# Second layer's MLP: the first two expansion chunks split by contraction halves, 512 features each, and both multiplied by the first token tile around the second tile's transposes

### What does this kernel compute?

```
y  = concat(mixers) @ w_out                                   # 256 x 1024
x  = x + ga1 * rmsnorm(y, g_post_mix)
hm = rmsnorm(x, g_pre_mlp) * (1 + sc2) + sh2                  # 256 x 1024
x  = x + ga2 * rmsnorm(square(relu(hm @ w_mlp1)) @ w_mlp2, g_post_mlp)   # 1024 -> 4096 -> 1024
```

### Which lines change?

Only the MLP of l = 1 changes, and in it the first group. The first two expansion chunks together still hold 1024 input features by 512 hidden ones, but U0 now holds the first 512 input features by all 512 hidden ones and U1 the other 512 input features. `first_pair` multiplies them with tokens stationary and 512 weight columns moving, both halves into one PSUM bank per token tile. Tile 0 takes U0 and half of U1 before tile 1's transposes and the rest of U1 after them; tile 1 then takes U0 and U1. `turn` copies 512 columns per tile, and eight transposes (`pair_turned`) in the middle of U2 replace the four before. `turn(0)` now stands behind tile 1's `features`; `turn(1)` waits until both chunks are done. Both halves of U1 are fed earlier on ScalarE and VectorE, and VectorE's last part of tile 0 (`features(0, (3,))`) moves behind tile 1's norm. In the first group the feeds of U2 and U3 both stand ahead of the ReLU of the pair, which waits for `pair_turned`. The first group stands outside the loop on both engines.

```diff
+def first_pair(k, pe, c, h, t, part, locals_):
+    w = {"hi": k.w_hi, "lo": k.w_lo}
+    chunk = c + part
+    for local in locals_:
+        kt = 4 * part + local
+        if t == 0 and local in (0, 2):
+            half_wait(k, pe, chunk, local // 2)
+        if kt % 2 == 0:
+            pe.wait_ge(k.s("h", "mlp1"), HF_PARTS * t + kt // 2 + 1)
+        at = kt * NT_ALL + t * 128
+        for p, (a, b) in enumerate(PASSES):
+            last = pe.matmul(pair_sums(k, c, t), h[a][:, at:at + 128], w[b][:, chunk.slot, local * 512:local * 512 + 512],
+                             start=kt == 0 and p == 0, stop=kt == KT - 1 and p == 2)
+    if t == 1 and local == 3:
+        last.then_inc(k.chunk_mm, 1)
+    elif part == 1 and local == 3:
+        last.then_inc(k.s("first_mm"), 1)
...
+def pair_turned(k, pe):
+    for t in range(2):
+        pe.wait_ge(k.s("first_copy"), first_count("mlp1", t))
+        for j in range(4):
+            at = t * 512 + j * 128
+            last = pe.transpose(k.banks(4 + j, 128, t * 128), k.R[:, 0, at:at + 128], k.C[:, C_IDENT:C_IDENT + 128])
+    last.then_inc(k.s("first_mm"), 1)
...
 def last_tile(k, pe, c, h, name):
+    if name == "mlp1":
+        chunk_waits(k, pe, c)
+        first_pair(k, pe, c, h, 0, 0, range(4))
+        occupied(k, pe, 2 * c.pair + 1, OCCUPIED)
+        first_pair(k, pe, c, h, 0, 1, (0, 1))
+        pe_tile(k, pe, name, 1)
+        first_pair(k, pe, c, h, 0, 1, (2, 3))
+        return
...
         if first and l == 1:
-            first_chunk(k, pe, at(0), h, "mlp1", 1)
-        for j in range(2 - l if first else 0, 4):
+            first_pair(k, pe, at(0), h, 1, 0, range(4))
+            chunk_waits(k, pe, at(1))
+            first_pair(k, pe, at(0), h, 1, 1, range(4))
+        for j in range(2 if first else 0, 4):
...
     def turn(t):
+        if f.to == "mlp1":
+            if t == 0:
+                act.wait_ge(k.s("first_mm"), 1)
+            else:
+                act.wait_ge(k.chunk_mm, (f.c + 5).first + 1)
+            act.activation(k.R[:, 0, t * 512:t * 512 + 512], pair_sums(k, f.c, t),
+                           ACT.Copy).then_inc(k.s("first_copy"), 1)
+            return
...
             norm(t)
-            if t == 3:
+            if t == 3 or f.to == "mlp1" and t == 1 and f.tiles == 2:
                 feed_hi(k, act, f.c + 5, (1,))
...
-    if f.to in ("mlp1", "ffn"):
+    if f.to == "ffn":
         turn(0)
...
         features(f.tiles - 1, range(HF_PARTS))
-    if f.tiles == 2:
+    if f.tiles == 2 and f.to != "mlp1":
         feed_hi(k, act, f.c + 5, (1,))
+    if f.to == "mlp1":
+        turn(0)
     if f.to in ("mlp1", "ffn"):
         turn(1)
...
+            c, paired = at(j), first and l == 1 and j < 2
+            if not paired:
+                feed_hi(k, act, c + 2)
+            elif j == 0:
+                feed_hi(k, act, c + 2)
+                feed_hi(k, act, c + 3)
...
+            if f.to == "mlp1" and t:
+                feed_lo(k, dve, f.c + 5, (0,))
+                norm(t)
+                features(0, (3,))
+                continue
...
+    if f.to == "mlp1":
+        feed_lo(k, dve, f.c + 5, (1,))
...
+        if l == 1:
+            up[0:2] = np.concatenate([chunked(a["w_mlp1"][l][r:r + 512, 0:512], 512, 512) for r in (0, 512)])
```

More of the change, by code:

```diff
@@ L632, in half_wait, with to_features @@
     pe.wait_ge(k.lo_done, c.value(lambda n: 2 * SPLIT_COUNT[n] + half - 1))
-def to_features(k, pe, c, h, kts, width, tiles, n, stride, before_kt=None, middle=None, last_first=None):
-    chunk_waits(k, pe, c)
+def to_features(k, pe, c, h, kts, width, tiles, n, stride, before_kt=None, middle=None, last_first=None, waits=True):
+    if waits:
+        chunk_waits(k, pe, c)
     w = {"hi": k.w_hi, "lo": k.w_lo}
@@ L791, in first_chunk, with pair_sums @@
         last.then_inc(k.chunk_mm, 1)
+def first_pair(k, pe, c, h, t, part, locals_):
[15 more added lines that the diff above has]
+        last.then_inc(k.s("first_mm"), 1)
+def pair_sums(k, c, t):
+    return k.banks(2 * (c + 1).pair + 1 - t, 512)
+def pair_turned(k, pe):
[5 more added lines that the diff above has]
+    last.then_inc(k.s("first_mm"), 1)
 def first_turned(k, pe, c, name, t):
@@ L805, in last_tile @@
 def last_tile(k, pe, c, h, name):
+    if name == "mlp1":
+        chunk_waits(k, pe, c)
+        first_pair(k, pe, c, h, 0, 0, range(4))
[4 more added lines that the diff above has]
+        return
     first_chunk(k, pe, c, h, name, 0)
[L808 to L811, removed]
+    occupied(k, pe, 2 * (1 - c.pair) + (name == "mix2"), OCCUPIED)
     pe_tile(k, pe, name, 1)
@@ L1153, in group @@
         if first and l == 1:
-            first_chunk(k, pe, at(0), h, "mlp1", 1)
-        for j in range(2 - l if first else 0, 4):
+            first_pair(k, pe, at(0), h, 1, 0, range(4))
+            chunk_waits(k, pe, at(1))
+            first_pair(k, pe, at(0), h, 1, 1, range(4))
+        for j in range(2 if first else 0, 4):
             to_features(k, pe, at(j), h, KT, 256, 2, n, NT_ALL,
-                        middle=(lambda: first_turned(k, pe, at(0), "mlp1", 1)) if first and l == 1 and j == 1 else
+                        waits=(l, first, j) != (1, True, 2),
+                        middle=(lambda: pair_turned(k, pe)) if (l, first, j) == (1, True, 2) else
                         (lambda: pe_mod_step(k, pe, MLP_TURNS[j - 1], 4)) if last and l == 0 and j in (1, 2) else None)
@@ L1762, in group @@
         for j in range(4):
-            c = at(j)
-            feed_hi(k, act, c + 2)
+            c, paired = at(j), first and l == 1 and j < 2
[4 more added lines that the diff above has]
+                feed_hi(k, act, c + 3)
             if last and l == 0 and j in (1, 2):
                 act_mod_step(k, act, MLP_TURNS[j - 1], 4)
-            act.wait_ge(k.chunk_mm, c.value(lambda m: m + 1))
+            if paired:
+                act.wait_ge(k.s("first_mm"), 2)
+            else:
+                act.wait_ge(k.chunk_mm, c.value(lambda m: m + 1))
             if j >= 2:
                 k.wait(act, "hidden", l, i * 4 + (j - 1))
-            act.activation(k.R[:, j % 2, 0:2 * n].rearrange("p (t n) -> p t n", t=2), k.two(c, n),
+            act.activation(k.R[:, j % 2, 0:2 * n].rearrange("p (t n) -> p t n", t=2),
+                           k.ps[:, 4 + 2 * j:6 + 2 * j, 0:n] if paired else k.two(c, n),
                            ACT.Relu).then_inc(k.act_read, 1)
@@ L1774, in group @@
                            ACT.Square).then_inc(k.s("squared"), 1)
-            if first and j == 0:
+            if first and l == 0 and j == 0:
                 act.wait_ge(rows_in(k), 32)
@@ L1787, in act_mlp @@
     else:
-        with run_loop(act, GROUPS1 - 1) as i:
-            group(lambda j: At(c0 + j, 8, i), i, False, False)
+        group(lambda j: At(c0 + j), 0, True, False)
+        with run_loop(act, GROUPS1 - 2) as i:
+            group(lambda j: At(c0 + 8 + j, 8, i), i + 1, False, False)
     group(lambda j: At(c0 + 8 * (GROUPS1 - 1) + j), GROUPS1 - 1, False, True)
@@ L2080, in dve_tail @@
         elif f.to:
+            if f.to == "mlp1" and t:
[3 more added lines that the diff above has]
+                continue
             if t:
-                features(t - 1, (3,) if f.to == "mlp1" else (2, 3))
+                features(t - 1, (2, 3))
             norm(t)
-    if f.tiles == 2:
+    if f.to == "mlp1":
+        feed_lo(k, dve, f.c + 5, (1,))
+    elif f.tiles == 2:
         feed_lo(k, dve, f.c + 5, (0,))
@@ L2474, in dve_mlp, with group @@
     c0 = FIRST["mlp", l]
-    def group(i, last):
-        at = (lambda j: At(c0 + 8 * i + j)) if last or l == 0 else (lambda j: At(c0 + j, 8, i))
+    def group(at, i, first, last):
         for j in range(4):
-            feed_lo(k, dve, at(j + 2))
+            if not (first and l == 1 and j < 2):
+                feed_lo(k, dve, at(j + 2))
+            elif j == 0:
+                feed_lo(k, dve, at(2))
+                feed_lo(k, dve, at(3))
             k.wait(dve, "squared", l, i * 4 + (j + 1))
@@ L2493, in dve_mlp @@
         for i in range(GROUPS1 - 1):
-            group(i, False)
+            group(lambda j: At(c0 + 8 * i + j), i, i == 0, False)
     else:
-        with run_loop(dve, GROUPS1 - 1) as i:
+        group(lambda j: At(c0 + j), 0, True, False)
+        with run_loop(dve, GROUPS1 - 2) as i:
             o.enter(i, 4)
-            group(i, False)
-        o.leave(GROUPS1 - 1)
-    group(GROUPS1 - 1, True)
+            group(lambda j: At(c0 + 8 + j, 8, i), i + 1, False, False)
+        o.leave(GROUPS1 - 2)
+    group(lambda j: At(c0 + 8 * (GROUPS1 - 1) + j), GROUPS1 - 1, False, True)
     dve_tail(k, dve, o, mlp_tail(k, l))
```

### What does the profiler show before the change?

The page is one execution under the profiler, slowest core; times in us unless marked ns, Lnnn a source line. Parts: engine busy times, 40 slices in busy tenths (PEclk is TensorE's granted clock), DMA queues, the critical chain, the costliest instruction groups (busy, mean ns, idle before and its releaser), DMA issues.

```text
span 1437.1 us, 21936 instructions
## 1 busy us (share of the span) xinstructions
PE 1391.0 (97%) x8658; PEld 1193.6 (83%) x8658; DVE 1004.3 (70%) x1524; ACT 660.6 (46%) x1042; POOL 75.2 (5%) x125
## 2 busy tenths in 40 slices
PE   5999999999999999999989999999999999999998
PEld 3787657898888887889857899889998999799996
DVE  3777576666885756678885665569997556786867
ACT  4421366641321404464276554454445664654544
POOL 0000000010001011000060000000000000000000
PEclk9999999999999999999999999999999999999999
DMA  9421461443635647345303464544454434444453
GB/s 385 188 80 67 179 232 31 147 161 117 252 141 210 211 161 299 131 151 205 117 30 133 147 234 179 201 176 166 172 176 176 145 135 147 176 176 179 174 205 117
DMA packets 39510, 241.06 MB, mean 168 GB/s; under 512 B 4496, under 2 KB 4928, under 8 KB 15488
## 3 DMA queue, kind: packets, MB, share of 16 engines
q1 hardware_dynamic: 28624, 198.92, 37.9%
q0 software_dynamic: 10800, 40.92, 8.3%
HBM read 238.75 MB, written 1.07 MB: 167 GB/s over the span
## 4 chain that ended last, share of the span: by engine, by line
PE 85%; DVE 7%; DMA 3%; ACT 3%; issue 1%; SPq 0%; DVEq 0%; ACTq 0%; POOLq 0%
PE ps L648 44%; PE ps L694 23%; PE ps L617 2%; PE ps L668 2%; DMA w<-in_stream 2%; DVE w_lo L484 2%; PE ps L750 1%; PE ps L1053 1%; PE ps L933 1%; DMA U<-in_start 1%; PE ps L1086 1%; PE ps L1070 1%; PE ps L855 1%; PE ps L1058 1%; PE ps L786 1%
## 5 line engine op out<-in xcount | busy, mean ns | idle before, releaser
L648 PE MATMUL ps<-h_hi,w_hi 128*128 128x256 f32 (+1 forms) x1504 | 468.9, 312 | 3.8 <-DVE w_lo L484 1.2
L648 PE MATMUL ps<-h_hi,w_lo 128*128 128x256 f32 (+1 forms) x1504 | 464.8, 309 | 0.0
L648 PE MATMUL ps<-h_lo,w_hi 128*128 128x256 f32 (+1 forms) x1504 | 464.6, 309 | 0.0
L474 ACT ACTIVATE w_hi<-w 128x1024 fp32r<-128x1024 f32 x332 | 333.2, 1053 | 257.1 <-DMA w<-in_stream 257.0
L484 DVE TENSOR_TENSOR w_lo<-w,w_hi 128x1024 fp32r<-128x1024 f32 x332 | 390.5, 1219 | 69.2 <-ACT w_hi L474 65.0
L648 PEld LDWEIGHTS ps<-h_hi,w_hi 128*128 128x128 f32 x1504 | 286.9, 191 | 21.4 <-issue 4.4
L648 PEld LDWEIGHTS ps<-h_lo,w_hi 128*128 128x128 f32 x1504 | 287.0, 191 | 14.8 <-issue 0.5
L648 PEld LDWEIGHTS ps<-h_hi,w_lo 128*128 128x128 f32 x1504 | 286.9, 191 | 14.6
L694 PE MATMUL ps<-w_hi,g_hi 128*128 128x512 f32 x472 | 185.1, 392 | 1.5 <-DVE g_lo L2483 0.8
L694 PE MATMUL ps<-w_hi,g_lo 128*128 128x512 f32 x472 | 183.8, 389 | 0.0
L694 PE MATMUL ps<-w_lo,g_hi 128*128 128x512 f32 x472 | 183.8, 389 | 0.0
(11 more groups left out here) (317 smaller groups left out, 1787.1 us busy)
## 6 DMA issues: line engine op xcount, KB each, us to landing
w<-in_stream SPq DMA_DIRECT2D x176, 1024.0 KB, 4.8
hf<-in_mod_blocks POOLq DMA_DIRECT2D x38, 512.0 KB, 4.1
SW<-in_mod_blocks POOLq DMA_DIRECT2D x18, 512.0 KB, 5.0
U<-in_start SPq DMA_DIRECT2D x4, 1024.0 KB, 16.0
GA<-gates POOLq DMA_DIRECT2D x6, 512.0 KB, 4.8
w<-in_start SPq DMA_DIRECT2D x2, 1024.0 KB, 9.9
w<-in_stream SPq DMA_DIRECT2D x4, 512.0 KB, 7.2
GA<-in_start SPq DMA_DIRECT2D x2, 1024.0 KB, 11.2
```

Of the source, the lines that this page charges most:

```text
L474: act.activation(k.w_hi[:, c.slot, half], k.w[:, c.slot, half], ACT.Copy).then_inc(k.hi_done, 1)
L648: last = pe.matmul(k.banks(2 * c.pair, n, j * (512 if tiles == 2 else n)), w[a][:, c.slot, at:at + 128], h[b][:, kt * stride:kt * stride + n],
```

### How long did it take before?

| | |
|---|---|
| median of 3 runs | 1442.84 us (1442.06 to 1443.97) |
| profiled execution, its own time | 1438.94 us |
| span of that execution | 1437.1 us |
| TensorE busy | 1391.0 us, 97% of the span |
| VectorE, ScalarE, GpSimd busy | 70%, 46%, 5% |
| mean granted TensorE clock | 0.999 of full speed |

### What did the forecast say?

TensorE, busy 97% of the span, was taken as the bound. Order of work +2.5 us and clock fall +1.7 made +4.2 on 1442.84, forecast 1447.0 us, range 1442.6 to 1449.0.

### What happened to the run time?

The kernel needs nearly the same time, 0.29% more.

The changed kernel takes 1446.01 us (median of 12 runs, 1444.1 to 1449.0), the kernel before 1442.74 (12 runs, 1440.3 to 1443.97). The ratio of the runs is 1.0029, with an interval of 1.0022 to 1.0036, so the change costs between 3.2 and 5.2 us. The profiled execution took 1444.97 us, with a span of 1443.2.

The account below looks back on a forecast made before the run.

Parts of the forecast that it names:

- Up to the end of the pair: From U0's start at 782.92 to the pair's end of pace at 797.60, with a new 1.1 us gap in U1.
- The wait that the change adds: Before U2, TensorE stands still 4.4 us while ScalarE's copy, table load, Exp and feed follow the pair.
- The table load: In ScalarE's chain before U2: load costs 1.28 us, without the skill page's drain of about 1380 ns.
- Behind it: U2 and U3 after the gap run without further waits; contraction at 814.65 against 812.14, difference +2.5 us.
- the fourth case: U3 or the contraction also wait, or the lower clock lasts through all of U2: +6 to +8 us, chance 0.08.
- The clock falls: In the 4.4 us gap before U2 the granted clock falls to 1.2 GHz, as after 4.0 us at the end.
- The clock's price: U2 resuming at the lower clock loses 1.7 us, from a slow stretch of at most 3.5 us; bounds 0 to 5.8.
- The total: Whole kernel: +4.2 us, giving 1447.0 us, profiled execution 1443.1; own range +3.2 to +6.0.
- The 4.0 us as a mark: Rest after the last matmul before the clock fell, one observation, set against the 4.4 us gap before U2.
- the right case: The gap before U2 opens and the clock falls in it: +4.2 us, 1447.0 us, chance 0.45.
- the second one: The gap before U2 opens but the clock holds: +2.5 us (1.2 to 3.5), 1445.3 us, chance 0.35.
- The third case: U2's feed runs in ScalarE's pause before the pair's copy, so the 4.4 us gap vanishes: -1.9 us, chance 0.12.

Follow-up runs that it names:

- the filled kernel: Changed kernel plus five float32 matmuls of 512 columns on constants between the pair and U2; 1443.83 us, ratio 1.0013 to before.
- the last three variants: Changed kernel with U2's and U3's feeds ahead of turn(1): repeated, with tile 0's last feature part before tile 1's norm, without U0-U1 constant matmuls; ratios 0.9987, 0.9984, 0.9984.

### Why was the prediction right, step by step?

- **Up to the end of the pair: right.** From U0 to the end of the pair's pace 14.68 us were worked out; 798.62 + 0.23 - 784.18 = 14.67 were measured. The gap in U1 was set at 1.1, counted from the pace of the transposes; the row's 0.77 counts from their modelled end, and by the pace it is 791.88 - (790.07 + 0.87) = 0.94.
- **The wait that the change adds: right, and shown.** 4.4 was worked out, 4.41 measured, in the order copy, table load, Exp, feed. Taking the feed out of the chain removes the gap; taking the table load out shortens it by 1.52.
- **The table load: right by the rows.** Between copy and load and between load and Exp lie 0.01 to 0.02 us again. The drain of about 1380 ns that the Trainium skill's page "ScalarE: Activation LUTs", section "What ACT_TABLE_LOAD costs", adds is not seen here either: the gap is 4.4, not 5.8.
- **Behind it: right.** At the upper clock U2 and U3 take 12.49 us in the filled kernel (817.99 - 805.50) against 12.47 worked out; neither U3 nor the contraction waited, and in the changed kernel the clock was back before U2's second half, so the fourth case did not occur.
- **The clock falls: right as to the event.** It fell at 802.83, 0.6 us before U2 resumed. Every one of the 12 runs has a mean clock of 0.997 or less, where the filled kernel has 0.998 or more in 10 of 11; that fits a fall here in each run, but only the profiled one shows its place.
- **The clock's price: the term that was mis-sized.** The prediction took 1.7 us from a slow stretch of at most 3.5. The profile has 6.8 us at 1.2 GHz: 24 matmuls in 5.29 instead of 2.88 and eight transposes in 1.25 instead of 0.87, 2.8 us. The stretch at the start of the span was no measure for it: TensorE worked for 6.2 us at the lower level, from 803.42 to 809.66, before the clock rose. The size differs from fall to fall: in the kernel with the table load ahead U2's first half lost 4.47 - 2.98 = 1.5 us, close to the 1.7.
- **The total: met in part by luck.** The forecast +4.2 was 2.5 for the order and 1.7 for the clock. The seam of the profiled execution gives 2.5 and 2.8, 5.3 together, and that execution took 1444.97 us where 1443.1 was forecast. Over the runs the changed kernel is 3.3 us above before by the medians and 4.2 by the ratio (3.2 to 5.2). That the ratio meets the forecast to the tenth does not make the 1.7 right.
- **The 4.0 us as a mark: wrong.** The prediction set the gap of 4.4 beside the 4.0 after which the clock fell at the end. A gap of 2.89 and one of 2.44 cost the clock as well, and there it fell only after the work had resumed; and behind the last matmul it falls after 3.5 to 4.9 us in four profiles of the kernel before. So the forecast chose the right case over the second one by a comparison, 4.4 against 4.0, that does not hold.
- **The third case** named the right place: with the feed ahead the seam was to be 1.9 us shorter than before, and it is 2.2.

What stays open is why the kernels with the feeds ahead run at a mean clock 0.0007 to 0.0009 lower than the kernel before, and whether that costs them time: their gain over the runs, 1.3 and 1.9 us, is smaller than the 2.2 of the seam, but not by more than its intervals.

### What carries over to other kernels?

When an instruction on an in-order engine gets a later thing to wait for, list everything queued behind it and ask which engine starves; here a copy that waits for the pair held the feed of the next weights, and moving two feeds ahead of it turned +4.2 us into -1.3 in one measurement and -1.9 in the next. An idle stretch of the engine ahead of such a wait (4.87 us here) is the sign that work behind it could have run earlier. Compare a local change by the length of its own stage at the same granted clock, since falls of the clock elsewhere move the whole by more than the change.

### What did the runs show of the hardware that was not expected?

- The clock can fall after the work has resumed: after a rest of 2.89 us it fell at about 805.58, 0.58 us into U2, and after one of 2.44 in the kernel with VectorE's old order, 0.8 us into the work. Rests of 1.53 and 0.76 us close together did not make it fall in the profile.
- The same rest does not always cost the clock: at 228 us, with rests of 1.46 and 0.35 us just before, it fell in three of four profiles of the unedited kernel, at 747 in one of four. That goes with much of the scatter: the 27 runs of before beside the last three variants average 1440.75 us at a mean clock of 1.0, 1441.77 at 0.999, 1442.84 at 0.998 and 1442.99 at 0.997.
- Behind the last matmul of one and the same kernel the clock fell after 3.5, 4.0, 4.7 and 4.9 us in four profiles.
